# A two-block transformer program on one core: transposed meta columns in other banks, the ends of the hybrid layers dealt anew, two output units alternating, the last turn of a mean behind the last matmuls

## The diff under test

In four parts:

1. Pair loop. The two transposes of 128 rows of the meta columns go into a spare part of ps_t; only one small transposition of 16 by 16 goes into proj, by a function of its own (`turn_meta_probabilities`) half way through chunk 1. The wait for proj_free goes with it. ACT copies the small part by a call of its own behind a new semaphore `small_turned`. The 16-row scores have two buffers.
2. Layer's end. Both squares have a buffer of their own, and both sums follow one another on PE. On DVE and ACT, gates, c_mean, take, hi and lo stand in another order.
3. The first three groups of output units 0 and 1 alternate (0.0, 1.0, 0.1, 1.1, 0.2, then pw, then 1.2), SP's loads with them; N_PW is 86 in place of 84. One piece instead of three is left between pw and the wait on y_split 7.
4. Tail. `turn_shift(0)` stands behind the last matmuls instead of before their last group.

```diff
-N_LRU, N_PW, LAYER_PIECES = 67, 84, 115
+N_LRU, N_PW, LAYER_PIECES = 67, 86, 115
...
+        sms = [sm_even, two.take(META + 1, 2)]
+        conv_squares = [conv_sq, s2.rearrange(...)[:, 0:2 * T].rearrange("p (a b) -> p a b", a=2)]
...  SP
-                for chunk in (1, 2, 3):
-                    load_piece(rows_of(w_out, chunk, 0))
+                for chunk in (1, 2):
+                    for column in (0, UNIT_N):
+                        load_piece(rows_of(w_out, chunk, column))
+                load_piece(rows_of(w_out, 3, 0))
                 for half in range(2):
                     load_piece(rows_of(io["conv_pw_w_2"][l], 0, half * UNIT_N))
-                for chunk in (1, 2, 3):
-                    load_piece(rows_of(w_out, chunk, UNIT_N))
+                load_piece(rows_of(w_out, 3, UNIT_N))
...  ACT
                     act.wait_ge(turned_2, PAIRS_2 * l + i + 1)
-                    act.activation(ptm[0:2 * META], proj[0:2 * META, 2 * bank, 0:T], ACT.Copy).then_inc(ptm_ready, 1)
+                    act.activation(ptm[0:2 * META, META:T]..., ps_t[0:2 * META, :, 3 * P:4 * P], ACT.Copy)
                     act.activation(pt2, ps_t[:, :, 0:384], ACT.Copy).then_inc(pt2_ready, 1)
+                def copy_turned_meta(i):
+                    act.wait_ge(small_turned, PAIRS_2 * l + i + 1)
+                    act.activation(ptm[0:2 * META, 0:META], proj[0:2 * META, ..., 0:META], ACT.Copy).then_inc(ptm_ready, 1)
...
                         copy_turned(i - 1)
+                        copy_turned_meta(i - 1)
                     exponentials(i)
...  PE
-                    pe.wait_ge(proj_free, o0 + output + 3)
...
+                def turn_meta_probabilities(i):
+                    output = U_PAIR + i
+                    pe.wait_ge(proj_free, o0 + output + 3)
+                    pe.transpose(proj[0:2 * META, 2 * ((o0 + output) % 2), 0:META], sms[i % 2]..., ident[0:META, 0:META]).then_inc(small_turned, 1)
...
-                    pieces(unit, norm, (1,))
+                    pieces(unit, norm, (1,), halfway=lambda: turn_meta_probabilities(i - 1))
...
                 conv_square_sums(0)
-                pieces(U_CGATE, norm, (2,))
                 conv_square_sums(1)
-                pieces(U_CGATE, norm, (3,))
+                pieces(U_CGATE, norm, (2, 3))
...
                     project(O_OUT, (group,))
+                    if group < 2:
+                        project(O_OUT + 1, (group,))
...
-                project(O_OUT + 1, (0, 1, 2))
+                project(O_OUT + 1, (2,))
                 pe.wait_ge(y_split, 7 * l + 7)
                 project(O_OUT, (3,))
...  tail
-                            elif group == PIECES - 1:
-                                turn_shift(0)
...
                     pe.wait_ge(residual_copied, 4)
+                    turn_shift(0)
                     shift_rows(0, SHIFT_BANKS[0])
```

More of the change, by code:

```diff
@@ L275, in build_program @@
         pt2 = two.take(2, 384)
-        sm = two.take(META + 1, 2)
+        sm_even = two.take(META + 1, 2)
         turn_t = two.take(2, T)
@@ L1005, in set_sinks @@
                                    scale=-1.0)
-                    act.activation(sm[0:META, META, :], sinks[0:META, l, head:head + 2], ACT.Copy, scale=-1.0).then_inc(sinks_in, 1)
+                    act.activation(sms[i % 2][0:META, META, :], sinks[0:META, l, head:head + 2], ACT.Copy, scale=-1.0).then_inc(sinks_in, 1)
                 def exponentials(i):
                     n = PAIRS_2 * l + i
+                    sm = sms[i % 2]
                     act.wait_ge(neg_max_ready, n + 1)
@@ L1110, in square_conv @@
                 def square_conv(half):
[L1111 to L1114, removed]
+                    act.activation(conv_squares[half], conv[:, 2 * half:2 * half + 2, :], ACT.Square).then_inc(c_squared, 1)
                 hi(1)
                 copy_turned(7)
+                copy_turned_meta(7)
                 act.wait_ge(conv_tap, TAPS * (l + 1))
@@ L1121, in _ @@
                 m.then_inc(lru_exp, 1)
+                act.wait_ge(c_centred, l + 1)
                 square_conv(0)
+                square_conv(1)
                 hi(1)
@@ L1141, in _ @@
                 hi(1)
+                take(U_CGATE + 1, c_gates[:, 2:4, :], 0.5)
                 act.wait_ge(c_scaled, l + 1)
@@ L1151, in _ @@
                 hi_of(lru_t, slice(8, 12))
-                take(U_CGATE + 1, c_gates[:, 2:4, :], 0.5)
                 hi(1)
@@ L1446, in next_split, with multiply_piece @@
                 return p % PIECES
-            def multiply_piece(banks, operand_2, chunk, first, last, width=T):
+            def multiply_piece(banks, operand_2, chunk, first, last, width=T, halfway=None):
                 s = next_split()
                 for kk in range(PK):
+                    if kk == PK // 2 and halfway is not None:
+                        halfway()
                     k = chunk * PK + kk
@@ L1459, in _, with pieces @@
                 raw, norm, y = raws[l], norms[l], ys[l]
-                def pieces(output, operand_2, chunks, width=T):
+                def pieces(output, operand_2, chunks, width=T, halfway=None):
                     bank = 2 * ((o0 + output) % 2)
@@ L1466, in pieces @@
                             pe.wait_ge(proj_free, o0 + output + 1)
-                        multiply_piece(proj[:, bank:bank + 2], operand_2, chunk, chunk == 0, chunk == PIECES - 1, width)
+                        multiply_piece(proj[:, bank:bank + 2], operand_2, chunk, chunk == 0, chunk == PIECES - 1, width, halfway)
                 def mean_sums():
@@ L1572, in turn_probabilities @@
                 def turn_probabilities(i):
-                    output = U_PAIR + i
-                    bank = (o0 + output) % 2
                     pe.wait_ge(p_2_ready, PAIRS_2 * l + i + 1)
                     pe.wait_ge(o_2_taken, PAIRS_2 * l + i + 1)
-                    pe.wait_ge(proj_free, o0 + output + 3)
                     if i == 6:
@@ L1652, in conv_square_sums @@
                     for t in range(2):
-                        m = pe.matmul(ps_s[:, 1, 0:T], ones, conv_sq[:, t, :], start=half + t == 0, stop=half + t == 2)
+                        m = pe.matmul(ps_s[:, 1, 0:T], ones, conv_squares[half][:, t, :], start=half + t == 0, stop=half + t == 2)
                     m.then_inc(c_sq_summed, 1)
```

55 lines of the change are left out of this document (28 added, 27 removed).

## The computation

```python
def _hybrid_layer(h, ...):
    proj = h @ w_in
    (c_val, c_glu, c_gate, q, k, v, a_gate, r_x, r_gate) = jnp.split(proj, ...)
    c = _causal_depthwise_conv(c_val * jax.nn.sigmoid(c_glu), conv_dw_w, conv_dw_b)
    c = jax.nn.silu(_layer_norm(c, conv_ln_g, conv_ln_b))
    y_conv = (c @ conv_pw_w + conv_pw_b) * jax.nn.silu(c_gate)
    att = _sliding_window_sink_attention(rot(q), rot(k), v, attn_sinks)
    y_attn = att * jax.nn.silu(a_gate)
    r = _rg_lru(_causal_depthwise_conv(r_x, ...), ...)
    y_lru = r * jax.nn.silu(r_gate)
    mixed = jnp.concatenate([y_conv, y_attn, y_lru], axis=-1) @ w_out
    return _layer_norm(DEEPNORM_ALPHA * h + mixed, ln_post_g, ln_post_b)
```

## Where the time went without the edit

| | us |
|---|---|
| median of 3 runs | 2794.6 (2794.08 to 2794.93) |
| profiled execution, its own time | 2790.34 |
| its span | 2788.5 |
| busy PE / DVE / ACT / POOL | 2734.0 / 1828.0 / 1417.6 / 144.7 |
| hybrid layers 0 and 1 in the span | 1935 to 2360, 2360 to 2788 |

### Profiler output for the unedited kernel

How to read it: one execution, slowest core, us unless ns; L and a number is a source line. 1 busy time by engine, 2 the same in 40 slices (tenths; PEclk the granted TensorE clock), 3 DMA queues, 4 the chain that set the end, 5 groups by cost and what they waited for, 6 DMA issues and landing times.

```text
span 2788.5 us, 45244 instructions
## 1 busy us (share of the span) xinstructions
PE 2734.0 (98%) x17005; PEld 2443.1 (88%) x17005; DVE 1828.0 (66%) x2422; ACT 1417.6 (51%) x2192; POOL 144.7 (5%) x138
## 2 busy tenths in 40 slices
PE   8999999999999999999999999999999999999898
PEld 7888888888888888888888888888998899998787
DVE  7565665556565666656666656657888675788676
ACT  6444444444454544444444444545745754646764
POOL 0000000000000010101001010000000000000000
PEclk9999999999999999999999999999999999999999
DMA  7555565555655556665555565566543345543353
GB/s 232 178 178 181 179 184 178 180 178 179 182 179 186 181 167 178 184 180 180 177 181 178 178 181 181 182 188 185 171 139 117 118 151 174 167 138 112 122 175 127
DMA packets 472600, 474.43 MB, mean 170 GB/s; under 512 B 17674, under 2 KB 467746, under 8 KB 472226
## 3 DMA queue, kind: packets, MB, share of 16 engines
q1 hardware_dynamic: 472244, 472.87, 55.3%
q10 hardware_dynamic: 256, 0.18, 0.0%
HBM read 470.86 MB, written 2.13 MB: 170 GB/s over the span
## 4 chain that ended last, share of the span: by engine, by line
PE 89%; DVE 6%; ACT 4%; issue 1%; DMA 0%; SPq 0%; ACTq 0%; DVEq 0%
PE proj L1249 33%; PE proj L1251 17%; PE proj L1264 9%; PE proj L1436 5%; PE proj L1437 5%; PE proj L1438 5%; PE proj L1266 4%; PE proj L1677 2%; DVE scratch L2271 1%; DVE w_both L2102 1%; PE ps_s L1340 1%; PE ps_s L1323 1%; PE proj L1679 1%; PE ps_t L1330 1%; ACT w_both L877 1%
## 5 line engine op out<-in xcount | busy, mean ns | idle before, releaser
L1249 PE MATMUL proj<-operand,w_both 128*128 128x512 f32 x4096 | 1447.0, 397 | 2.0 <-DVE w_both L1777 2.0
L1777 DVE TENSOR_TENSOR w_both<-w_raw,w_both 128x1024 fp32r<-128x1024 f32 x644 | 803.8, 1251 | 689.2 <-ACT w_both L667 688.4
L667 ACT ACTIVATE w_both<-w_raw 128x1024 fp32r<-128x1024 f32 x644 | 681.9, 1059 | 913.2 <-PE proj L1251 700.4
L1251 PE MATMUL proj<-operand,w_both 128*128 128x256 f32 x4096 | 1145.3, 280 | 0.0
L1249 PEld LDWEIGHTS proj<-operand,w_both 128*128 128x128 f32 x4096 | 768.2, 188 | 179.1 <-issue 2.2
L1251 PEld LDWEIGHTS proj<-operand,w_both 128*128 128x128 f32 x4096 | 773.1, 189 | 0.8
L1436 PE MATMUL proj<-operand,w_both 128*128 128x272 f32 (+1 forms) x1540 | 457.4, 297 | 4.6 <-DVE operand L2338 4.5
L1437 PE MATMUL proj<-operand,w_both 128*128 128x272 f32 (+1 forms) x1540 | 449.4, 292 | 0.0
L1438 PE MATMUL proj<-operand,w_both 128*128 128x272 f32 (+1 forms) x1540 | 448.3, 291 | 0.0
L2102 DVE TENSOR_TENSOR w_both<-w_raw,w_both 128x1024 fp32r<-128x1024 f32 x226 | 277.8, 1235 | 172.4 <-ACT w_both L877 171.1
L1264 PE MATMUL proj<-w_both,operand 128*128 128x512 f32 x1024 | 363.2, 399 | 0.0
(11 more groups left out here) (382 smaller groups left out, 2086.4 us busy)
## 6 DMA issues: line engine op xcount, KB each, us to landing
w_raw<-in_a_w_in_dram SPq DMA_DIRECT2D x256, 512.0 KB, 3.7
w_raw<-in_w_in_dram SPq DMA_DIRECT2D x160, 512.0 KB, 3.7
w_raw<-in_b_w_in_dram SPq DMA_DIRECT2D x128, 512.0 KB, 3.9
w_raw<-in_kv_w_dram SPq DMA_DIRECT2D x128, 512.0 KB, 3.9
w_raw<-in_a_w_out_dram SPq DMA_DIRECT2D x64, 512.0 KB, 4.5
w_raw<-in_b_w_out_dram SPq DMA_DIRECT2D x64, 512.0 KB, 4.5
w_raw<-in_w_out_dram SPq DMA_DIRECT2D x64, 512.0 KB, 3.4
scratch<-in_a_rel_bias_dram SPq DMA_DIRECT2D x16, 256.0 KB, 3.7
```

Of the source, the lines that this page charges most:

```text
L667: act.activation(w_hi[:, s], w_raw[:, s], ACT.Copy).then_inc(hi_ready, 1)
L1249: pe.matmul(proj[:, 2 * bank + t, :], w_hi[:, s, kk, cols], rhs[:, k, :], start=first and k == 0, stop=False)
L1251: m = pe.matmul(proj[:, 2 * bank + t, 0:S], w_lo[:, s, kk, cols], rhs[:, k, 0:S], start=False, stop=last and end)
L1777: dve.tensor_tensor(w_lo[:, s], w_raw[:, s], w_hi[:, s].bitcast(F32), ALU.subtract).then_inc(pieces_split, 1)
```

## Forecast, written ahead of the run

The prediction took TensorE (PE), busy for 98% of the span, as the bound. Its terms, -0.7 + 1.9 + 0.9 + 1.1 + 2.6 - 1.1 = +4.7 us, gave 2799.3 against the median of 2794.6; range 2788 to 2806.

## Timing with the edit

About level: a run takes 0.26% more time than it did.

| | before | changed |
|---|---|---|
| median, runs of one group | 2797.1 us (11 runs, 2792.1 to 2801.1) | 2805.9 us (11 runs, 2801.7 to 2807.2) |
| ratio, with its 95% interval | | 1.0026 (1.0017 to 1.0034) |
| profiled execution, its own time | 2790.34 | 2801.8 |
| span | 2788.5 | 2800.0 |

A forecast was written before the change was run, and what follows sets the result against it.

The forecast's parts named there:

- the case forecast: Whole kernel: new waits at both layer ends, loop idle time under other names; +4.7 us, bounds +2.5 to +7, chance 0.38.
- my own mark of 5.6: Whole kernel: a measurement tells about 0.2% from no change, 5.6 us; a smaller difference counts as the same.
- Pair loop, -0.7: Pair loop: DVE and ACT set the pace, so PE's idle time mostly moves; -0.7 us for both layers.
- Layer ends, +2.8 and +1.1: Layer ends: new waits before the first and last output groups; +1.9 and +0.9 us in layer 0, +1.1 in layer 1.
- POOL, 1.3 on one instruction: Layer end: POOL's attention multiply delays one DVE instruction, silu(3), by 1.3 us, bounds 0 and 1.5.
- Clock, +2.6: Behind the new wait before piece 89: low clock costs 1.3 us in each layer, bounds 0 to 1.5 and 0 to 1.8.
- Tail, -1.1: Tail: the shift's transpose moved behind the last matmuls gains 1.1 us, bounds -1.9 and -0.8.
- Rival A: Layer ends: nothing lost beside the new waits, clock holds and POOL stands clear; +0.3 us, 2794.9, chance 0.29.
- C: Layer ends: pieces 81, 82 and y_split 7 come in time, so waits go; -20 us, 2774.7, chance 0.09.
- D: Pair loop: its waits really leave, with some low clock beside them; -15 us, 2779.6, chance 0.11.
- B: Layer ends: low clock takes in pieces 82 and 83 too, both layers; +7 to +11 us, likeliest 2803, chance 0.13.

The follow-up runs named there:

- loop_only: The kernel before with part 1 of the change alone (pair loop): ratio 0.9998 to the kernel before.
- light runs: Convolution taps of pair iterations 2 to 5 cut to 16 of 272 columns, on the kernel before and on loop_only; spacings fell to 16.16 and 16.24 us.
- pool_small: Changed kernel with POOL's attention multiplication over 16 of 272 columns: piece 81 starts 24.31 us behind the first square sum against 25.71.
- end_only: The kernel before with parts 2 and 3 alone (layer's end, alternating output units): ratio 1.0038 to the kernel before.
- best: Changed kernel with early tanhs and roots, lo(81) and lo(82) before y_lo_of(3), take(19) behind the affine, last splits first: 0.9928 to the kernel before, median 2772.2 us.
- split_first: Changed kernel with three hi and three lo moved behind the last splits, on ACT and DVE: ratio 0.9985 to the kernel before.
- pw_early: Changed kernel with the two pointwise pieces two places earlier (84 and 85), output groups still alternating: ratio 0.9980 to the kernel before.

## Afterwards

### Why the prediction was right, and where its sizes were off

The measured time is in the range (2805.9 is just under its upper end; on the 2794.6 ahead of the prediction the ratio makes 2801.9), and the case forecast is the one that came: the square sum's wait gone, a wait of 5.2 expected and 4.86 with 0.32 found before the first groups, 3.9 expected and 3.74 found before the last, in both layers, and the loop's idle time under other names. The sum was +4.7, the trace's +7.6 and the ratio's +7.3, both over the forecast's own +2.5 to +7; by my own mark of 5.6 it is slower, to which I had given 0.27, and the same 0.53, though the ratio's interval takes in that mark. Point by point:

- *Pair loop, -0.7.* Measured -0.6 in the changed kernel, +0.1 in loop_only. Right that DVE and ACT give the pace; the light runs show it. Not forecast: the gain is first real (3 us in the first spacing) and is then spent in the fourth spacing and at the gates.
- *Layer ends, +2.8 and +1.1.* Measured +3.3 and +1.5, so 0.5 and 0.4 too small: 0.2 in the chain to piece 81 and 0.2 from there to piece 82, which starts 31.25 behind the first square sum in both layers where I had 30.83. From there to piece 89 it is 25.16 in layer 0 against 25.17. Two slips of working are small beside it: 2221.11 + 6 x 3.04 + 0.2 is 2239.55 and not 2239.7, and 2249.4 + 5 x 3.04 + 9.97 less 2272.6 is 1.97 and not 1.9.
- *POOL, 1.3 on one instruction.* Measured 1.40, on the multiply and not on the silu I named. What I let through to piece 82, 0.9, was too little: pool_small gives 1.24.
- *Clock, +2.6, the term that was mis-sized.* Measured 1.6 and 2.4, so +4.0. The step that failed is "0 to 1.5 and 0 to 1.8. I take 1.3 each": in layer 1 the clock was low for 6.8 us, 5.1 of them behind the wait. The bounds came from two stretches of 3.3 us, and two readings of the trace before stood beside them that are wrong. Its low stretches were not each one piece long: in the pair loop stand two of 6.6 us and more. And L1653's wait of 2.0 was followed by the low clock in layer 1, though not in layer 0:

```profile
2171.00:2177.60 6.60, 6.60 (x33) 5.65 (x33) 6.53 (x13) 1.08 (x2) 0.00 (x0) 0.50 0.29 87
...
2648.80:2652.10 3.30, 3.30 (x13) 2.87 (x12) 2.45 (x3) 0.62 (x1) 0.77 (x1) 0.50 0.47 159
```

Nor does the layer decide the length. Behind the same wait of 3.74 pool_small has the long stretch in layer 0 (2.3 us lost) and the short one in layer 1 (1.5), and end_only the short one in both (1.6 and 1.5). What decides it stays open.

```profile
2279.20:2285.80 6.60, 4.98 (x22) 4.98 (x23) 1.56 (x3) 0.13 (x1) 0.00 (x0) 0.50 0.27 91
```

- *Tail, -1.1.* Measured -0.8.

Rival A fell with the clock, and its support, that waits of 2.0 cost no clock, holds for layer 0 alone. C fell with 4.9 us before piece 81; its -20 is about what best then measured (20.1 by the ratio). D fell with loop_only. B's +7 to +11 holds the measured size, but by chance: its low clock in pieces 82 and 83 didn't come; at piece 81 it had ended by 2253.7 and, in layer 1, by 2680.3, ahead of piece 82 at 2254.91 and 2681.83. Runs split_first, pw_early and best show the waits' cause, since each goes when its order is turned; for the wait before the last groups from both sides, path and cover, and for the two before the first groups with the orders of ACT and DVE turned all together.

### What to carry to other kernels

Before a step is moved forward on one engine, follow the queue of the engine that must feed it: here the groups could alternate (in best they still do), but one lo behind a split, one take ahead of an affine and one hi ahead of a last split turned 13.4 us of waits into some 19, and kept the lower clock behind them. A wait that is taken away pays only if the engine that paces the loop has room; look for the idle time in *its* gaps first. And where little cover lies between a product and its use, don't let a prefetch that waits for the consumer itself stand in that path.

### What the runs showed that I had not expected

- The low clock behind a wait of the same 3.74 us lasted 3.4 us in layer 0 and 6.8 in layer 1 of one execution, and cost 1.6 and 2.4; in another it was the other way round.
- POOL's multiply, held up by a silu that had begun, then took 3.67 in place of 2.53 (kernel before, at 2228.57) in its own row, and made the next DVE instruction pay 1.4.
- Identical instructions of block 1 reached the second block's first score between 2066.0 and 2075.7 us in different executions; the time of a whole profile is no measure of a change of this size.
